# A query projection with features as output rows, and the low parts of weights on one engine instead of two

### What is the reference?

```python
def sink_attention(q, k, v, valid, sinks):
    s = jnp.einsum('bqngd,bknd->bngqk', q, k).astype(jnp.float32)
    s = jnp.where(valid, s, -jnp.inf)
    sk = sinks.astype(jnp.float32).reshape(1, ATT_KV_HEADS, ATT_GROUP, 1, 1)
    m = jnp.maximum(jnp.max(s, -1, keepdims=True), sk)
    e = jnp.exp(s - m)
    p = e / (jnp.sum(e, -1, keepdims=True) + jnp.exp(sk - m))
    return jnp.einsum('bngqk,bknd->bqngd', p.astype(v.dtype), v)
...
def swa_sample(h, k_all, v_all, w_q, sinks, w_o):
    B, T, _ = h.shape
    q = (h @ w_q).reshape(B, T, ATT_KV_HEADS, ATT_GROUP, HEAD_DIM) * (HEAD_DIM ** -0.5)
    valid = jnp.ones((k_all.shape[1],), dtype=bool)
    o = sink_attention(q, k_all, v_all, valid, sinks).reshape(B, T, ATT_HEADS * HEAD_DIM)
    return o @ w_o
...
    for layer in range(DEPTH):
        h = rmsnorm(x, norm_mix[layer])
        if layer < N_A:
            y, s = gla_mixer(h, gla_s[layer], gla_w_in[layer], gla_w_g2[layer], gla_b_g2[layer],
                             gla_g_onorm[layer], gla_w_out[layer])
...
        else:
            j = layer - N_A
...
                y = swa_sample(h, k_all, v_all, att_w_q[j], att_sinks[j], att_w_o[j])
        x = x + y
        y, b = conv_ffn(rmsnorm(x, norm_ffn[layer]), ffn_buf[layer], ffn_w_up[layer],
                        ffn_conv_w[layer], ffn_conv_b[layer], ffn_w_down[layer])
...
        x = x + y
        if layer == N_A - 1:
            kv = rmsnorm(x, norm_kv) @ w_kv
...
    y = rmsnorm(x, norm_final)
```

### Which lines change?

The query projection gives features as rows at once: each of its eight weight tiles now holds all 1024 inputs of 128 features, the weights are stationary, and the 82 tokens move. The transposes of the query rows and the two copies out of PSUM go. Five of the tiles run ahead of the transposes of the values, the sixth behind them, and the last two around the second scores. GpSimd makes no low parts any more; VectorE makes all of them, the output projection's between the steps of the attention. ScalarE rounds one more of these tiles ahead of its copies of the values. The host packs the query weights in the new order.

```diff
@@ -136,15 +136,9 @@
 HSLOT, _, HPREV = slot_plan(HI_SLOTS, NATIVE)
 
 
-def pool_takes(n):
-
-    return T_AO <= n < T_F1 - 2
-
-
-HI_COUNT, LO_COUNT = [], []
+PARTS_COUNT = []
 for _n in range(NTILES):
-    HI_COUNT.append(sum(_m not in NATIVE for _m in range(_n + 1)))
-    LO_COUNT.append(sum(pool_takes(_m) == pool_takes(_n) and _m not in NATIVE for _m in range(_n + 1)))
+    PARTS_COUNT.append(sum(_m not in NATIVE for _m in range(_n + 1)))
 
 
 def width(n):
...
@@ -481,22 +474,22 @@
                     act.wait_ge(att_w, 2 * H)
                 act.activation(WH[HSLOT[m]][:, 0:width(m)], WRAW[SLOT[m]][:, 0:width(m)], ACT.Copy).then_inc(w_hi, 1)
 
-        def rest_to(e, n, on_pool=False):
-
-            while next_rest[on_pool] <= min(n, NTILES - 1):
-                m = next_rest[on_pool]
-                if pool_takes(m) == on_pool and m not in NATIVE:
-                    e.wait_ge(w_hi, HI_COUNT[m])
+        def rest_to(v, n):
+
+            while next_rest[0] <= min(n, NTILES - 1):
+                m = next_rest[0]
+                if m not in NATIVE:
+                    v.wait_ge(w_hi, PARTS_COUNT[m])
                     w = width(m)
-                    e.tensor_tensor(WL[SLOT[m]][:, 0:w], WRAW[SLOT[m]][:, 0:w], f32(WH[HSLOT[m]][:, 0:w]), ALU.subtract)\
-                        .then_inc(w_lo_p if on_pool else w_lo_v, 1)
-                next_rest[on_pool] += 1
+                    v.tensor_tensor(WL[SLOT[m]][:, 0:w], WRAW[SLOT[m]][:, 0:w], f32(WH[HSLOT[m]][:, 0:w]), ALU.subtract)\
+                        .then_inc(w_lo, 1)
+                next_rest[0] += 1
 
         def wait_tile(pe, n):
             if n in NATIVE:
                 pe.wait_ge(w_in[SLOT[n]], 16 * USE[n])
             else:
-                pe.wait_ge(w_lo_p if pool_takes(n) else w_lo_v, LO_COUNT[n])
+                pe.wait_ge(w_lo, PARTS_COUNT[n])
 
         def fm(pe, n, out, xhi, xlo, cols, blocks=range(KT), fresh=None):
 
...
@@ -1421,6 +1411,12 @@
             if f == 0:
                 mm.then_inc(rows_half, 1)
 
+        def query_tile(pe, t):
+
+            o = N1 * (t % 4)
+            fm(pe, T_AQ + t, PS[:, Q_BANKS[t // 4], o:o + N1], XCH, XCL, ALL, fresh=(xcl, 0) if t == 0 else None)\
+                .then_inc(tile_used, 1)
+
         def turn_rows(pe, rows, f, bank, done):
 
             for j in range(4):
@@ -1438,7 +1434,8 @@
                     stat(pe, 2)
 
             pe.wait_ge(late_free, L_KV)
-            rows_product(pe, T_AQ, XCH, XCL, Q_BANKS[0], 0, range(KT), xcl)
+            for t in range(5):
+                query_tile(pe, t)
 
             pe.wait_ge(late_free, L_KV + 2)
             pe.wait_ge(log_ms, 3)
@@ -1448,19 +1445,14 @@
             for i, c in enumerate((E + CH, E)):
                 mm = pe.transpose(PS[0:CH, GST, 256 + 128 * i:384 + 128 * i], VF[:, c + 128:c + AKEYS], ident)
             mm.then_inc(vt_full, 1)
-            rows_product(pe, T_AQ, XCH, XCL, Q_BANKS[1], 1, range(KT // 2))
-
-            pe.wait_ge(q_rows, 1)
-            turn_rows(pe, QR, 0, 0, qt_full)
-            rows_product(pe, T_AQ, XCH, XCL, Q_BANKS[1], 1, range(KT // 2, KT))
-
+            query_tile(pe, 5)
             pe.wait_ge(q_cols, 1)
             pe.wait_ge(mask_hi, 1)
             att_scores(pe, 0)
-            pe.wait_ge(q_rows, 2)
+            query_tile(pe, 6)
+            att_scores(pe, 1)
+            query_tile(pe, 7)
             pe.wait_ge(vs_done, 1)
-            turn_rows(pe, QR, 1, 1, qt_full)
-            att_scores(pe, 1)
             pe.wait_ge(sk_new, 1)
             pe.wait_ge(q_cols, 2)
             for n in range(2, NSTEPS + 3):
@@ -1573,23 +1565,18 @@
             act.wait_ge(rstd, 3)
             act.activation(RBQ[:, 0:SL], RB[:, HIST:HIST + SL], ACT.Copy, scale=HD ** -0.5)
             act.activation(RBQ[:, SL:N1], RB[:, HIST + OWN0:T], ACT.Copy, scale=HD ** -0.5).then_inc(rbq, 1)
-            round_to(act, T_AO)
-
             act.wait_ge(s_att, 32)
             act.activation(MASK[:, :], ACN[0:1, A_OWN:A_OWN + 2 * AKEYS], ACT.Copy)
             act.activation(ONE[:, :], ONEH[0:1, :], ACT.Copy, scale=float(DV)).then_inc(mask_hi, 1)
             act.wait_ge(late_free, L_KV + 1)
             act.activation(SK[:, :, WIN:SKEYS], KT2[:, :, 0:SL], ACT.Copy).then_inc(sk_new, 1)
-            act.wait_ge(rows_half, 1)
-            act.activation(QR[:, 0:512], PS[0:N1, Q_BANKS[0], :], ACT.Copy).then_inc(q_rows, 1)
+            round_to(act, T_AO + 1)
             act.wait_ge(vs_full, 1)
             act.activation(VS[:, :], PS[0:SL, 1, 384:512], ACT.Copy).then_inc(vs_done, 1)
             act.wait_ge(vt_full, 1)
             act.activation(VT[:, :, :], PS[:, GST, 0:256].rearrange("p (w d) -> p w d", w=2), ACT.Copy)
             act.activation(VB[:, :, :], PS[0:CH, GST, 256:512].rearrange("p (w d) -> p w d", w=2), ACT.Copy).then_inc(vt_done, 1)
             round_to(act, T_AO + 6)
-            act.wait_ge(tile_used, DN_EARLY + KT)
-            act.activation(QR[:, 512:D], PS[0:N1, Q_BANKS[1], :], ACT.Copy).then_inc(q_rows, 1)
             att_exp(act, 0)
             att_exp(act, 1)
             for n in range(NSTEPS + 4):
@@ -1657,6 +1644,7 @@
                 mm.then_inc(late_free, 1)
                 rest_to(v, T_AQ + 1 + 3 * i)
             rest_to(v, T_AQ + 7)
+            rest_to(v, T_AO + 2)
             v.wait_ge(rbq, 1)
             v.wait_ge(q_zero, 1)
             query_cols(v, 0)
@@ -1677,13 +1665,14 @@
                     x, (hi, lo) = heads_out(n - 4)
                     v.wait_ge(zh, n - 3)
                     v.tensor_tensor(lo, x, f32(hi), ALU.subtract).then_inc(zl, 1)
+                rest_to(v, T_AO + min(n + 1, 7))
             rest_to(v, T_F1 + 2)
 
             v.wait_ge(xt_done, 1)
             for f in range(2):
                 c = slice(512 * f, 512 * f + 512)
                 if f == 0:
-                    v.wait_ge(rows_half, 2)
+                    v.wait_ge(rows_half, 1)
                 else:
                     rest_to(v, T_F1 + 5)
                     x_parts(v, 0)
@@ -1704,8 +1693,8 @@
 
         def query_cols(v, f):
 
-            v.wait_ge(qt_full, f + 1)
-            q = PS[:, f, 0:4 * N1].rearrange("p (m q) -> p m q", m=4)
+            v.wait_ge(tile_used, DN_EARLY + 4 * (f + 1))
+            q = PS[:, Q_BANKS[f], 0:4 * N1].rearrange("p (m q) -> p m q", m=4)
             m = slice(4 * f, 4 * f + 4)
             todo = [(QS[:, m], slice(0, 128), slice(0, SL))]
             for a in range(2):
@@ -1754,7 +1743,6 @@
             pool.wait_ge(late_free, L_KV + 2)
             pool.dma_start(O["k_new"], KT2[0:HD]).then_inc(s_pool_out, 16)
             pool.dma_start(O["v_new"], VF[:, :]).then_inc(s_pool_out, 16)
-            rest_to(pool, T_F1 + 1, True)
 
 
         UB, TB, DB = (0, 1), (2, 3), (4, 5)
...
@@ -2113,7 +2098,7 @@
         c = slice(128 * t, 128 * t + 128)
         put(T_R + t if t < T_V - T_R else T_R3 + t - (T_V - T_R), blocks(w_in[:, 2 * qk + vw:2 * qk + 2 * vw][:, c]))
         put(T_WO + t, blocks(w_out[:, c]))
-        put(T_AQ + t, w_q[c])
+        put(T_AQ + t, blocks(w_q[:, c]))
         put(T_AO + t, w_o[c])
     up, down = i["ffn_w_up"], i["ffn_w_down"]
     for t in range(2 * FT):
...
```

More of the change, by code:

```diff
@@ L344, in build @@
         YO = at("y_rows", [N1, D], hist_area + 4 * 4096)
-        QR = at("query_rows", [N1, D], hist_area + 4 * 4096)
         assert (len(WRAW), len(WH)) == (RAW_SLOTS[-1][1], HI_SLOTS[-1][1])
@@ L354, in build @@
         w_hi = sem("w_hi")
-        w_lo_v, w_lo_p = sem("w_lo_v"), sem("w_lo_p")
+        w_lo = sem("w_lo")
         s_x = [sem(f"s_x{i}") for i in range(KT)]
@@ L386, in build @@
         x_own, xch, xcl = sem("x_own"), sem("xch"), sem("xcl")
-        tile_used, rows_half, q_rows, qt_full, q_cols = (sem(n) for n in ("tile_used", "rows_half", "q_rows", "qt_full", "q_cols"))
+        tile_used, rows_half, q_cols = (sem(n) for n in ("tile_used", "rows_half", "q_cols"))
         vt_full, vt_done, vs_full, vs_done, sk_new, rbq = (sem(n) for n in ("vt_full", "vt_done", "vs_full", "vs_done", "sk_new",
@@ L447, in load_tiles @@
                 sp.dma_start(WRAW[SLOT[n]][:, 0:width(n)], A["w_tiles"][n, :, 0:width(n)]).then_inc(w_in[SLOT[n]], 16)
-        next_round, next_rest = [0], {True: 0, False: 0}
+        next_round, next_rest = [0], [0]
         def round_to(act, n):
@@ L1377, in ffn0_pool @@
                 pool.tensor_copy(TLC[:, 0, c, 2:4], U[t % 2][:, SL:SL + 2]).then_inc(tails, 1)
-                rest_to(pool, T_UP + t + 7, True)
-            rest_to(pool, T_DN + 3 * DN_GROUP - 1, True)
             for m in range(KT):
@@ L1386, in ffn0_pool @@
                     add_square(pool, m, 2)
-                rest_to(pool, T_DN + 3 * m + 12, True)
         STEPS = [("own", p) for p in range(N_OWN // 2)] + [("sample", 0), ("halo", 0)]
@@ L1990, in ffn1_dve @@
                 if f == 0:
-                    v.wait_ge(rows_half, 3)
+                    v.wait_ge(rows_half, 2)
                 else:
@@ L2015, in ffn1_pool @@
```

(3 more changed lines are left out.)

### What does the profiler show before the change?

One profiled execution on the slowest core, in us unless ns is written; L12 is line 12 of the kernel. 1 busy time (PEld: TensorE's weight loads), 2 busy tenths in 40 slices (PEclk: granted clock), 3 DMA queues, 4 the chain that ended last, 5 costly groups with the idle time before them and its releaser, 6 DMA issues.

```text
span 592.5 us, 11892 instructions; the slowest of 8 cores (586.6 to 592.5 us)
## 1 busy us (share of the span) xinstructions
PE 565.0 (95%) x3714; PEld 487.8 (82%) x3714; DVE 430.9 (73%) x737; ACT 333.5 (56%) x581; POOL 172.0 (29%) x307
## 2 busy tenths in 40 slices
PE   3999999999999999999999999999999999997994
PEld 2999998988989999999999999998666655554652
DVE  3868728687685869999999933785421668998994
ACT  5675534444455767776776624675531567565643
POOL 3100400331300325555555400214900012534341
PEclk9999999999999999999999999999855799998998
DMA  7946522202221996555554456667880199999601
GB/s 189 319 140 195 178 74 73 72 5 68 72 108 50 302 336 209 173 177 177 170 167 151 149 171 167 203 184 211 243 265 1 26 314 339 342 313 360 223 1 29
DMA packets 30782, 102.94 MB, mean 174 GB/s; under 512 B 3678, under 2 KB 6142, under 8 KB 30720
## 3 DMA queue, kind: packets, MB, share of 16 engines
q1 hardware_dynamic: 30064, 100.84, 54.4%
q0 software_dynamic: 512, 1.31, 0.9%
q10 hardware_dynamic: 144, 0.02, 0.0%
HBM read 100.33 MB, written 1.95 MB: 173 GB/s over the span
## 4 chain that ended last, share of the span: by engine, by line
PE 83%; DVE 5%; issue 4%; ACT 3%; POOL 2%; DMA 1%; SPq 0%; ACTq 0%; DVEq 0%; POOLq 0%
PE ps L509 33%; PE ps L1246 11%; PE ps L663 8%; PE ps L1417 4%; PE ps L1184 4%; PE ps L1796 3%; POOL conv_out L2027 2%; PE ps L1825 2%; ACT w_hi L482 2%; PE ps L552 2%; PE ps L1792 1%; PE ps L1551 1%; PE ps L1552 1%; DVE w_lo L491 1%; DMA w_raw<-in_w_tiles 1%
## 5 line engine op out<-in xcount | busy, mean ns | idle before, releaser
L491 DVE TENSOR_TENSOR w_lo<-w_raw,w_hi 128x1024 fp32r<-128x1024 f32 (+1 forms) x167 | 197.8, 1213 | 6.3 <-ACT w_hi L482 6.1
L482 ACT ACTIVATE w_hi<-w_raw 128x1024 fp32r<-128x1024 f32 (+1 forms) x173 | 172.4, 1036 | 16.2 <-PE ps L509 10.8
L509 PE MATMUL ps<-x_act_hi,w_hi 128*128 128x274 f32 x488 | 142.6, 292 | 0.0
L509 PE MATMUL ps<-x_act_lo,w_hi 128*128 128x274 f32 x488 | 141.8, 291 | 0.0
L509 PE MATMUL ps<-x_act_hi,w_lo 128*128 128x274 f32 x488 | 141.5, 290 | 0.0
L509 PEld LDWEIGHTS ps<-x_act_lo,w_hi 128*128 128x128 f32 x488 | 92.5, 190 | 0.1
L509 PEld LDWEIGHTS ps<-x_act_hi,w_hi 128*128 128x128 f32 x488 | 92.0, 189 | 0.2
L509 PEld LDWEIGHTS ps<-x_act_hi,w_lo 128*128 128x128 f32 x488 | 92.1, 189 | 0.0
L2027 POOL TENSOR_SCALAR conv_out<-up_cols,conv_taps 128x82 f32<-128x82 f32 x42 | 33.5, 809 | 110.1 <-DVE up_cols L1969 110.1
L1246 PE MATMUL ps<-gated_hi,w_hi 128*128 128x274 f32 x176 | 51.0, 290 | 0.0
L1246 PE MATMUL ps<-gated_lo,w_hi 128*128 128x274 f32 x176 | 51.0, 290 | 0.0
(11 more groups left out here) (332 smaller groups left out, 1215.8 us busy)
## 6 DMA issues: line engine op xcount, KB each, us to landing
w_raw<-in_w_tiles SPq DMA_DIRECT2D x176, 512.0 KB, 6.5
w_raw<-in_w_tiles SPq DMA_DIRECT2D x8, 384.0 KB, 3.8
x_act<-in_x_act SPq DMA_DIRECT2D x8, 137.0 KB, 4.5
x_hist<-in_x_hist SPq DMA_DIRECT2D x8, 127.0 KB, 6.0
consts<-in_consts SPq DMA_DIRECT2D x1, 731.0 KB, 11.2
sample_state<-in_state_gla SPq DMA_DIRECT2D x1, 512.0 KB, 6.3
out_gla_p<-prompt_state_new SPq DMA_DIRECT2D x1, 512.0 KB, 4.4
out_gla_s<-sample_state_new SPq DMA_DIRECT2D x1, 512.0 KB, 5.0
```

The costliest lines, as they stand in the source:

```text
L482: act.activation(WH[HSLOT[m]][:, 0:width(m)], WRAW[SLOT[m]][:, 0:width(m)], ACT.Copy).then_inc(w_hi, 1)
L491: e.tensor_tensor(WL[SLOT[m]][:, 0:w], WRAW[SLOT[m]][:, 0:w], f32(WH[HSLOT[m]][:, 0:w]), ALU.subtract)\
L509: mm = pe.matmul(out, w[SLOT[n] if w is WL else HSLOT[n]][:, c], x[:, k, cols], start=k == 0 and a == 0, stop=k == KT - 1 and a == 2)
```

### What were the times without the change?

| what | value |
|---|---|
| time, median of 3 runs | 593.49 us (592.98 to 593.5) |
| profiled execution | 594.05 us; span of its slowest core 592.5 us |
| TensorE busy (matmuls) | 565.0 us, 95% |
| VectorE, ScalarE, GpSimd busy | 430.9, 333.5 and 172.0 us |
| share of TensorE in the chain that ended last | 83% |
| low parts on GpSimd, 415 to 430 us | 6, of 2372 ns each |
| low parts on VectorE | 167, of 1213 ns each |

### What happened to the run time?

Slower: a run takes 4.4% more time than it did.

The changed kernel takes 620.09 us (median of 4, 619.53 to 620.52) where the kernel before takes 593.50 us: a ratio of 1.044 (95% interval 1.040 to 1.047), 26.6 us slower. That is outside the stated range, and close to the 618 us that the prediction gave for the case that the lower clock meets the query tiles.

What follows compares the result with a forecast made beforehand. TensorE bounds the stretch from key and value product to output projection. Query tiles add 9.5 us, a later clock fall returns 1 to 2 us, VectorE's gain mostly vanishes: about 8 us slower, 601.5 us, range 591 to 618.

Steps and rivals of the forecast that it cites:

- the stated range: Whole kernel: 591 to 618 us around the predicted 601.5 us.
- the case that the lower clock meets the query tiles: Query projection: the six tiles after the first two cost double, some 16 us more, up to 618 us.
- the direction: Whole kernel: slower, given a chance of 0.77, against 0.15 for faster and 0.08 for the same.
- the floor of each new matmul: Query projection: loading a new 128x128 block sets about 0.11 us a matmul, 2.64 us a tile.
- its sum at full clock: Query projection on TensorE: eight tiles take 21.1 us against 11.1 us and 0.56 us of transposes, adding 9.5 us.
- its case of blocks that load in half that time: Query projection: rounded blocks load in half the time, tiles take 1.4 us, other gains save 3 us: 590.5 us.
- a fall later than that of the kernel before: TensorE clock: denser work before 436 us should postpone the fall seen at 426 us, worth 1 to 2 us.
- the gain was there and vanished, as forecast: First softmax normalization: VectorE's 3.2 us gain mostly vanishes, because it now stands behind the last tile's query columns.

### Why the prediction had the direction right and the size wrong

**Main cause.** The change turns 48 matmuls of 512 columns into 192 of 82 columns, each with a new stationary block of 128x128, and the clock falls to 1.2 GHz in the third of eight tiles. The query projection takes 35.3 us of TensorE instead of 11.1 us: 24.2 us of the 26.6 us that the kernel lost. At the full-clock distance of 0.111 us the tiles would have taken 21.3 us, so 10.2 us of this is the number of loads and 14.0 us the clock.

**The distance of the new matmuls: right.** The prediction took the load of a block, 0.11 us, as the floor of each new matmul, from two-column matmuls of the gated-attention stage. Measured were 0.111 us with 82 columns, 0.111 with each token moved twice (164 columns) and 0.117 with three copies (246), at full clock: up to 164 columns the distance does not hang on the columns. So its sum at full clock held (21.3 us for eight tiles, 21.1 predicted), and its case of blocks that load in half that time did not come. The Trainium skill ("TensorE: Matmul & The Clock Gate", section on LDWEIGHTS) has a load take its columns divided by 1.2 in ns, whatever its rows: 107 ns for 128, as an estimate by that page. The trace agrees at full clock (111 ns from one matmul to the next); at 1.2 GHz it shows 213 ns, and there the measurement decides.

**The clock: wrong, and this is the step that failed.** The prediction summed the query tiles at full clock, since it took them for dense work, and even credited 1 to 2 us for a fall later than that of the kernel before, at 426 us. The clock fell at 414.3 us, and the tiles behind that cost 14.0 us more than at full clock. That the early fall comes with the thin tiles and not with the stage was shown by moving more: with the same loads in the same order, but the 82 tokens moved three times over in each matmul, the first five tiles ran at full clock to their end and took 14.1 us instead of 20.3, and the transposes of probabilities started 12.7 us earlier on core 0 (443.14 against 455.85 us). In two such runs the kernel lost 11.1 and 12.2 us (median span of cores 0 to 3, against the kernel before run beside it), where the change, in runs of its own, lost 25.5 us by the same measure. With the tokens moved twice over it lost 17.6 us: the clock held for six tiles and was lost behind them. So half of the loss or somewhat more hangs on the clock, which agrees with the 14.0 us above. What is left with three copies, 11 to 12 us, is near the 10.2 us of the loads, with a slow seventh tile (4.09 us on core 0) and 3.0 us of waits for query columns in it. What in the moving of few columns made the clock fall is not shown.

The trace of the kernel before had the warning. This is its busy time in a stretch of the attention:

```profile
445.00:450.00 5.00, 5.00 (x21) 2.96 (x20) 1.74 (x6) 1.46 (x6) 0.00 (x0) 0.50 0.00 0
```

TensorE's row is full there, and the clock stands at 0.50. A full row was thus no ground to count on the full clock. Nor were the two-column matmuls of the gated attention: they stood at full clock, but in a stretch of 3.5 us (171.97 to 175.51 us) between matmuls of 274 columns, where the query tiles fill 20 us and more. The prediction did name the fall within the tiles as a side case, with six tiles at half speed for some 16 us, up to 618 us; that is the case that came, and the sum of 601.5 us rested on the other.

**The low parts: the gain was there and vanished, as forecast.** Taken alone, their move from GpSimd to VectorE shortened the first normalization from 3.7 to 0.55 us and made the kernel 4.7 and 8.4 us faster in two runs (median span of cores 0 to 3). In the changed kernel the normalizations take 0.55 us too, but they stand behind the last query tile's columns: TensorE waits there for 1.4 us in all, and goes on 26 us late. Of the gain alone some 1.6 us is the shorter normalization: the transposes behind it started that much sooner, and cores whose clock fell as before were 1.5 to 1.7 us shorter. The rest came with cores on which the attention kept the full clock for longer; why they did is not known. On the long normalization the Trainium skill ("SBUF — State Buffer", section on its two separate sides) has the port pair that VectorE and GpSimd share as an exclusive lock, held for a whole instruction. The 3.7 us beside GpSimd's operations, and 0.55 us once they are gone, are in line with it. But the normalization began at 426.32 us and ended at 430.05, 0.4 us behind GpSimd's last operation, so it outlasted the end of one operation, at 427.3 us, and waited through the next.

**The removed copies and transposes** were 0.56 us of TensorE before, and no run shows their removal alone.

**The last tiles between the first scores** cost no wait of their own: behind the sixth tile the first scores start without one, and the only wait of TensorE in this stretch is the 1.4 us behind the eighth. Another order of the tiles was not tried.

### What carries over to other kernels?

Count stationary blocks as well as moved columns: swapping the operands of a product to save transposes can multiply the loads, here 48 to 192, and the cost is read from the distance between the thinnest matmuls in the trace. Then ask whether the granted clock will hold, and look for stretches like the new one in length as well as in shape: a full TensorE row stands at both levels, and the two levels differ by a factor of 1.9 in matmul distance here. Run a change in two parts by halves: here one half alone gained 4.7 to 8.4 us while both together lost 26.6 us. The other half alone was not run, and the two do not simply add up, since in the whole change the gain of the first is hidden behind the last query tile.

### What did the runs show of the hardware that was not expected?

The same 192 loads cost 0.111 us each whether 82 or 164 columns follow, but the granted clock held through the five tiles ahead of the transposes (13.4 us) with 164 columns and only for 5.6 us with 82, with TensorE's rows full in both. Moving copies that nobody needs cut the loss from 25.5 us to 17.6 (two copies) and to 11 or 12 us (three), by the median span of cores 0 to 3.

With one GpSimd burden gone the attention kept full clock on some cores and not on others of the same run: cores 0 to 3 spanned 575.0 to 587.5 us in one execution.
